# A hybrid decoder layer on 8 cores: blanks in the gate sums, four turned tiles, other raw buffers, first norm by quarters

**Profiler page.** One profiled execution on the slowest core, in us unless ns is written; L12 is line 12 of the kernel. 1 busy time (PEld: TensorE's weight loads), 2 busy tenths in 40 slices (PEclk: granted clock), 3 DMA queues, 4 the chain that ended last, 5 costly groups with the idle time before them and its releaser, 6 DMA issues.

```text
span 332.9 us, 5191 instructions; the slowest of 8 cores (328.0 to 332.9 us)
## 1 busy us (share of the span) xinstructions
PE 312.9 (94%) x1886; PEld 269.1 (81%) x1886; DVE 211.2 (63%) x320; ACT 192.0 (58%) x291; POOL 134.2 (40%) x83
## 2 busy tenths in 40 slices
PE   6999999999999999999998996898999999999991
PEld 6778999888888999989897985676888888886770
DVE  2661668265546572336576538578798888878956
ACT  3665693656535634554344356465777777677750
POOL 4896442829476775945209239652000000000000
PEclk9999999999999999999999999997999999999998
DMA  7997530215823414235001985896799999999901
GB/s 164 340 311 261 193 128 2 63 65 134 227 83 121 133 65 128 69 125 169 20 3 62 289 275 203 271 343 222 208 299 324 338 353 341 309 309 354 355 12 63
DMA packets 18914, 64.37 MB, mean 193 GB/s; under 512 B 2496, under 2 KB 2496, under 8 KB 18888
## 3 DMA queue, kind: packets, MB, share of 16 engines
q1 hardware_dynamic: 18888, 64.03, 59.8%
HBM read 63.46 MB, written 0.56 MB: 192 GB/s over the span
## 4 chain that ended last, share of the span: by engine, by line
PE 54%; DMA 13%; issue 12%; DVE 9%; POOL 5%; ACT 5%; SPq 0%; DVEq 0%; ACTq 0%; POOLq 0%
PE ps L1043 14%; PE ps L1045 14%; PE ps L1044 14%; DMA raw<-w_gu 11%; PE ps L1065 4%; DVE x_t L866 2%; POOL w_lo L656 2%; PE ps L1201 2%; DMA x_raw<-xt 2%; PE ps L1184 2%; ACT w_hi L689 2%; PE ps L1064 1%; DVE y L846 1%; POOL probs L674 1%; ACT x_t L689 1%
## 5 line engine op out<-in xcount | busy, mean ns | idle before, releaser
L656 POOL TENSOR_TENSOR w_lo<-raw,w_hi 128x1024 fp32r<-128x1024 f32 (+1 forms) x22 | 54.5, 2488 | 32.2 <-ACT w_hi L689 31.8
L1043 PE MATMUL ps<-w_hi,x_t 128*128 128x256 f32 (+1 forms) x192 | 54.7, 285 | 0.3 <-DVE v_parts L902 0.2
L1045 PE MATMUL ps<-w_hi,x_t 128*128 128x256 f32 (+1 forms) x192 | 54.0, 281 | 0.0
L1044 PE MATMUL ps<-w_lo,x_t 128*128 128x256 f32 (+1 forms) x192 | 53.8, 280 | 0.0
L689 ACT ACTIVATE w_hi<-raw 128x1024 fp32r<-128x1024 f32 (+1 forms) x36 | 37.6, 1055 | 13.8 <-PE ps L1045 6.5
L866 DVE TENSOR_TENSOR x_t<-raw,x_t 128x1024 fp32r<-128x1024 f32 x27 | 38.0, 1418 | 9.8 <-ACT x_t L689 9.4
L1043 PE MATMUL ps<-x_t,w_hi 128*128 128x512 f32 x96 | 39.3, 410 | 0.9 <-DVE x_t L866 0.6
L1045 PE MATMUL ps<-x_t,w_lo 128*128 128x512 f32 x96 | 37.7, 393 | 0.0
L1044 PE MATMUL ps<-x_t,w_hi 128*128 128x512 f32 x96 | 37.7, 392 | 0.0
L1043 PEld LDWEIGHTS ps<-w_hi,x_t 128*128 128x128 f32 x192 | 36.2, 189 | 1.0 <-DVE v_parts L902 0.9
L1044 PEld LDWEIGHTS ps<-w_lo,x_t 128*128 128x128 f32 x192 | 36.2, 189 | 0.1
(11 more groups left out here) (133 smaller groups left out, 711.4 us busy)
## 6 DMA issues: line engine op xcount, KB each, us to landing
raw<-w_gu SPq DMA_DIRECT2D x22, 512.0 KB, 11.3
raw_late<-w_gu SPq DMA_DIRECT2D x22, 512.0 KB, 11.7
raw<-w_feat SPq DMA_DIRECT2D x16, 512.0 KB, 3.8
raw<-w_down SPq DMA_DIRECT2D x14, 512.0 KB, 10.8
raw<-w_out SPq DMA_DIRECT2D x8, 512.0 KB, 4.4
raw_late<-w_down SPq DMA_DIRECT2D x8, 512.0 KB, 10.6
x_raw<-xt SPq DMA_DIRECT2D x5, 512.0 KB, 10.3
raw<-w_v SPq DMA_DIRECT2D x4, 512.0 KB, 3.3
```

What stands on the lines that cost most here:

```text
L656: pool.tensor_tensor(lo, raw, hi.bitcast(F32), ALU.subtract).then_inc(lo_pool, 1)
L1043: pe.matmul(dst, w[0], v[0], start=first, stop=False)
L1044: pe.matmul(dst, w[0], v[1], start=False, stop=False)
L1045: return pe.matmul(dst, w[1], v[0], start=False, stop=last)
```

**Timings so far.**

| | us |
|---|---|
| three runs, median | 335.54 |
| lowest, highest | 335.39, 343.14 |
| profiled execution, its own time | 334.67 |
| its span, slowest core (the others 328.0 to 331.6) | 332.9 |

**Reference program.**

```python
# D_MODEL = SEQ = 1024, DEPTH = 1, 12 heads x 64 in three kinds, D_FF = 2816, alpha = 2 ** 0.25, f32
def hybrid_mixer(x, w_in, f_bias, conv_w, w_out, rel_bias):
    proj = x @ w_in              # q, k, v of 3 x 4 heads, conv b, c, h (256 each), 4 forget gates
    out_a = stick_breaking_attention(sb_q, sb_k, sb_v)             # heads 0 to 3
    out_b = dilated_window_attention(dl_q, dl_k, dl_v, rel_bias)   # heads 4 to 7
    log_f = log_sigmoid(fx_f + f_bias)
    out_c = forgetting_attention(fx_q, fx_k, fx_v, log_f)          # heads 8 to 11
    # z = q k / 8 + cum[query] - cum[key], cum = cumsum(log_f); causal softmax
    out_d = short_gated_conv(cv_b, cv_c, cv_h, conv_w)
    return concatenate([out_a, out_b, out_c, out_d], axis=-1) @ w_out

def reference(...):
    x = layer_norm(alpha * x + hybrid_mixer(x, ...), ln1_g, ln1_b)
    ffn = (silu(x @ w_gate) * (x @ w_up)) @ w_down
    return layer_norm(alpha * x + ffn, ln2_g, ln2_b)
```

**Change tried.**

- The blanks (keys before the sequence) of heads 8 to 11 are added once to the four rows of cumulated gates on VectorE, no longer to every head's 128 rows on GpSimd. The bias rows of head 10 take the buffer that held the blanks, and heads 9, 10 and 11 load theirs a step or more ahead.
- The four late raw buffers are opened after the scores of heads 8, 9, 10 and 11, and the order in which units take the nine is another.
- The low parts of all output weights, and of one more gate unit, are made by VectorE.
- From tile 16 on, turned probabilities have four places, not two, in PSUM and SBUF, and the steps of the last two pairs are put in another order.
- The first norm is written out by quarters, each turned at once, with the gate products of a quarter between; a few warming matmuls stand behind the first two quarters' turns.
- The core's own rows are loaded with the biases of head 8, the rows of the second norm after the tenth group's silu.

Cut to its core, without blank lines; `pt(n)`, `pt_bank(n)` and `pt_before(n)` give a tile's place in SBUF and PSUM and its place's last holder, `bias_count` the loads into a row so far; `load_rows` loads two rows to all partitions.

```diff
 SLOTS_EARLY = 4
 RAW_EARLY, RAW_LATE = 5, 4
-LATE_OPENED_BY = (10, 10, 10, 11)
+LATE_OPENED_BY = (8, 9, 10, 11)
 X_HALVED = 3
-WARM_START, WARM_LN = 44, 56
+WARM_START, WARM_LN, WARM_TURNS = 44, 56, (10, 8, 0, 0)
 QUANTA = 4
...
                 s += [("soft", hd), ("norm", hd)] + [("gates",)] * (hd == 4)
-                if hd + 2 < 12:
+                if hd + 2 in (6, 7, 8):
                     s.append(("bias", hd + 2))
+                elif hd in (7, 8):
+                    s += [[("bias", 9), ("bias", 10)], [("bias", 11)]][hd - 7]
             s.append(("v", kind, t))
             if kind == 1 and t == 3:
...
     o_halves = [("o", j, nh) for j in range(KC - 2) for nh in range(2)]
-    for sub in range(8):
-        n = 16 + sub
-        s += [("turn", n), ("copy", n)]
-        if sub == 0:
-            s.append(("norm", HEADS - 1))
-        for _ in range((2, 1, 2, 1, 1, 2, 0, 0)[sub]):
+    turns, sums = list(range(16, 24)), list(range(16, 24))
+    for what in LAST_PAIRS.split():
+        if what == "turn":
+            n = turns.pop(0)
+            s += [("turn", n), ("copy", n)] + [("norm", HEADS - 1)] * (n == 16)
+        elif what == "pv":
+            s += weighted(sums.pop(0))
+        else:
             s.append(o_halves.pop(0))
-        if sub:
-            s += weighted(n - 1)
-    s += weighted(23) + o_halves
-    s += [("o", 6), ("o", 7), ("ln1",)]
+    s += o_halves
+    s += [("o", 6), ("o", 7), ("ln1",), ("x1", 0), ("x1", 1), ("x1lo", 0)]
     for g in range(GROUPS):
-        s.append(("gu", g, 0))
         if g:
-            s += [("ht", g - 1)]
-        s += [("gu", g, part) for part in range(1, 4)]
+            s += [("gu", g, 0), ("ht", g - 1)] + [("gu", g, part) for part in range(1, 4)]
+        else:
+            s += [("gu", 0, 0), ("x1", 2), ("x1lo", 1), ("gu", 0, 1), ("x1", 3), ("x1lo", 2), ("gu", 0, 2),
+                  ("x1lo", 3), ("gu", 0, 3)]
         s += [("silu", g)]
         if g:
             s.append(("down", 2 * g - 2))
     return s
+LAST_PAIRS = "turn o turn o pv turn o pv turn o pv o turn pv o o turn turn pv turn o pv pv o pv"
 O_CHUNKS = [0, 1, 2, 3, 6, 7, 4, 5]
 HEADS = 12
...
+def late_raw(i):
+    return (1, 2, 3, 4, 5, 6, 7, 0)[i] if i < 8 else (1, 2, 3, 4, 8, 5, 6, 7, 0)[(i - 8) % 9]
...
             return steps.index((("turn", 18), ("turn", 19), ("copy", 19), ("copy", 21))[u[2]])
-        if u in (("gu", 1, 0), ("gu", 1, 1)):
-            return steps.index(("mix", 5))
+        if u[:2] == ("gu", 1) and u[2] < 2:
+            return steps.index((("pv", 22), ("mix", 5))[u[2]])
         if u[0] in ("gu", "wd"):
-            return max(steps.index(("ln1",)), min(uses[n]) - 9)
...
         slot[n], freed[n] = name, at if at >= 0 else None
-        if 0 <= n - first_late - RAW_EARLY < RAW_LATE:
-            at = max(at, steps.index(("scores", LATE_OPENED_BY[n - first_late - RAW_EARLY])))
+        if n >= first_late and late_raw(n - first_late) >= RAW_EARLY and n - first_late <= LATE_FIRST:
+            at = max(at, steps.index(("scores", LATE_OPENED_BY[late_raw(n - first_late) - RAW_EARLY])))
         at = max(at, last)
...
+def pt_slot(n):
+    return n % 2 if n < 16 else n % 4
...
         return "dve"
     if u[0] == "wo":
-        return "pool" if u[1] % 4 == 2 else "dve"
+        return "dve"
     if u[0] == "gu":
-        return "pool" if u[1] < 2 and u not in (("gu", 0, 0), ("gu", 1, 2)) else "dve"
+        return "pool" if u[1] < 2 and u not in (("gu", 0, 0), ("gu", 1, 2), ("gu", 1, 3)) else "dve"
     return "pool"
...
+        sb(last_pairs, "up_to_rest_1", [P, 12, D])
+        pt_more = sb(last_pairs, "pt_more", [P, 2, 4, 2, P], F32R)
...
+        def bias_slot(hd):
+            return {10: 2, 11: 0}.get(hd, hd % 2)
+        def bias_row(hd):
+            return blank_t[:, :] if bias_slot(hd) == 2 else bias_t[:, bias_slot(hd), :]
+        def bias_count(hd):
+            return 16 * sum(bias_slot(m) == bias_slot(hd) for m in range(4, hd + 1))
...
                     sp.wait_ge(tab_ready, 1)
                     sp.dma_start(tab_scr, rest[0:4, :, :].rearrange("p a n -> p (a n)")[:, 0:TAB])\
                       .then_inc(tab_stored, 16)
-                    sp.dma_start(blank_t[:, :], bass.AP(blank.tensor, S, [[0, P], [1, S]]))\
-                      .then_inc(blank_loaded[0], 16)
+                    sp.dma_start(blank_t[:, :], bass.AP(blank.tensor, 0, [[0, P], [1, S]]))\
+                      .then_inc(blank_loaded, 16)
                 elif what == "bias":
                     hd = a[0]
                     if hd < 6:
                         sp.wait_ge(probs_ready, 4)
                         sp.wait_ge(tab_stored, 16)
+                    elif hd < 10:
+                        sp.wait_ge(z_read_dve, hd - 2 - 4 + 1)
+                    elif hd == 10:
+                        sp.wait_ge(bias_ready, 4)
                     else:
-                        sp.wait_ge(z_read_dve, hd - 2 - 4 + 1)
+                        sp.wait_ge(z_read_dve, 8 - 4 + 1)
                     if hd < 8:
                         src = bass.AP(tab_scr.tensor, (hd - 4) * TAB + TAB - S - P + 1, [[1, P], [1, S]])
                     else:
                         if hd == 8:
-                            sp.wait_ge(bias_ready, 4)
-                            sp.dma_start(blank_t[:, :], bass.AP(blank.tensor, 0, [[0, P], [1, S]]))\
-                              .then_inc(blank_loaded[1], 16)
-                            sp.wait_ge(cum_ready, 1)
+                            sp.wait_ge(cum_ready, 2)
                             sp.dma_start(cum_scr, cum_t[:, :]).then_inc(cum_stored, 16)
                             sp.wait_ge(cum_stored, 16)
+                            sp.dma_start(y[:, :], x_own).then_inc(own_loaded, 16)
                         src = bass.AP(cum_scr.tensor, (hd - 8) * S, [[0, P], [1, S]])
-                    sp.dma_start(bias_t[:, hd % 2, :], src).then_inc(bias_loaded[hd % 2], 16)
-                elif st == ("scores", HEADS - 1):
+                    sp.dma_start(bias_row(hd), src).then_inc(bias_loaded[bias_slot(hd)], 16)
+                elif st == ("turn", 20):
                     sp.wait_ge(z_read_dve, 8)
-                    sp.dma_start(y[:, :], x_own).then_inc(own_loaded, 16)
-                    for k, row in enumerate((ln1_g, ln1_b, ln2_g, ln2_b)):
-                        sp.dma_start(ln_rows[:, k, :], bass.AP(row.tensor, 0, [[0, P], [1, D]]))\
-                          .then_inc(rows_loaded[k // 2], 16)
+                    load_rows(0, (ln1_g, ln1_b))
+                elif st == ("silu", GROUPS - 2):
+                    sp.wait_ge(pv_done, 24)
+                    load_rows(1, (ln2_g, ln2_b))
                 elif what == "ln2":
                     for half in range(2):
...
+                elif what == "blank":
                     hd = a[0]
-                    pool.wait_ge(bias_loaded[hd % 2], 16 * ((hd - 4) // 2 + 1))
-                    pool.wait_ge(blank_loaded[hd >= 8], 16)
-                    pool.tensor_tensor(bias_t[:, hd % 2, :], bias_t[:, hd % 2, :], blank_t[:, :], ALU.add)\
+                    pool.wait_ge(bias_loaded[bias_slot(hd)], bias_count(hd))
+                    pool.wait_ge(blank_loaded, 16)
+                    pool.tensor_tensor(bias_row(hd), bias_row(hd), blank_t[:, :], ALU.add)\
                         .then_inc(bias_ready, 1)
                 elif what == "scan":
...
                 dve.bn_aggr(mv[:, :], stats[:, :, :]).then_inc(ln_stats, 1)
+            def normalised(n, cols, first):
+                g, b = ln_rows[:, 2 * n, cols], ln_rows[:, 2 * n + 1, cols]
+                centred[0] += 1
                 dve.wait_ge(ln_stats, n + 1)
-                for half, cols in enumerate(halves):
-                    dve.scalar_tensor_tensor(out=y[:, cols], in0=y[:, cols], scalar=mv[:, 0:1], in1=g[:, cols],
-                                             op0=ALU.subtract, op1=ALU.mult).then_inc(y_centred, 1)
-                    if half == 0:
-                        dve.wait_ge(ln_std, n + 1)
-                        chain(dve.reciprocal(std[:, 1:2], std[:, 0:1]))
-                    dve.wait_ge(y_centred, 2 * n + half + 1)
-                    parts = 2 - n
-                    for part in range(parts):
-                        at = slice(cols.start + part * HALF // parts, cols.start + (part + 1) * HALF // parts)
-                        dve.scalar_tensor_tensor(out=y[:, at], in0=y[:, at], scalar=std[:, 1:2], in1=b[:, at],
-                                                 op0=ALU.mult, op1=ALU.add).then_inc(ln_done, 1)
+                dve.scalar_tensor_tensor(out=y[:, cols], in0=y[:, cols], scalar=mv[:, 0:1], in1=g,
+                                         op0=ALU.subtract, op1=ALU.mult).then_inc(y_centred, 1)
+                if first:
+                    dve.wait_ge(ln_std, n + 1)
+                    chain(dve.reciprocal(std[:, 1:2], std[:, 0:1]))
+                dve.wait_ge(y_centred, centred[0])
```

(132 more changed lines are left out.)

9 lines of the change are left out of this document (4 added, 5 removed).

**After the run.** The kernel now needs 0.88% more time.

The changed kernel took 338.67 us (median of six runs, 337.44 to 349.75). Against the kernel before, in the same rounds, the ratio is 1.0088 (95% interval 1.0051 to 1.0124): 0.9% or 3.0 us slower. The profiled execution took 338.86 us.

The account below looks back on a forecast made before the run. The prediction took TensorE, busy 94% of the span, to bound the kernel, with TensorE and loads neck and neck after the first norm. Gains of 2.7 + 1.5 + 0.5 = 4.7 us off 335.5 gave 330.8 us, range 326.0 to 335.5.

Parts of the forecast that it names:

- last two pairs of heads: Turning, weighting and output projection there: four turned tiles and VectorE a tile further ahead close most of 4.1 us open, 2.7 us.
- the term put at nothing: Bias adds taken off GpSimd: bring nothing by themselves, as TensorE has other work there; no gain counted.
- 1.5 us for the quarters: First norm: by quarters the first gate product starts some 1.8 us earlier, later quarters paced by VectorE; 1.5 us counted.
- 0.5 us for the clock: Gate products after the first norm: early ones ran at a lower clock and would find it up; 0.5 us.
- Full raw buffers: Start of the feed-forward: buffers expected full, as moved rows free 1.6 MB or 4.9 us of loads, so an earlier start helps.
- The strongest way to a loss that was named: Near the end: second norm's rows before last down weights cost 3.2 us, earlier start waited away, low parts delay tiles; 338 us.

**Why the prediction was wrong.**

The prediction was 330.8 us, 1.4% faster; measured were 338.67 us and a kernel 0.9% slower. In the traces (medians of eight cores) the second norm starts 3.1 us later than before, where 4.7 us earlier was forecast: 4.7 us were lost near 120 us, where nothing was forecast, 3.4 us won in the last two pairs of heads (2.7 forecast), and 1.9 us lost from the end of the output projection to the second norm (2.0 us of gain forecast).

**Main cause.** The change joins the blanks to the four rows of cumulated gates on VectorE, right behind the scan that cumulates them. This addition takes 3.17 us at about 120 us in the program, while GpSimd runs an addition of its own, and the evacuation of values and the reading of head 6's scores stand behind it. TensorE waits with head 7's scores for that reading (2.3 to 3.2 us on the eight cores, 0.3 us or less in the kernel before). Then the granted clock is lower for a while on seven of the eight cores: on core 1 it is 0.56 at 124 to 127 us and 0.87 at 127 to 130 us, between its levels of 1.2 and 2.4 GHz, where it had 1.00 until then. About half of the loss is the wait: core 6, whose clock stayed at 1.00, began the turns of heads 4 and 5 2.4 us later than in the kernel before, the other seven 4.1 to 6.1 us later. With the lower clock and the wait the turns of heads 4 and 5 begin at 133.0 us instead of 128.3, 4.7 us later. With this one addition put behind head 7's softmax it took 1.21 us, the turns began at 128.8 us, the clock stayed at 1.00, and the kernel took 334.33 us, 0.9897 of the kernel before (0.9853 to 0.9941), where the changed kernel had 1.0088. That this addition at this place made the kernel slower is shown. Its size is less sure: the second norm came 3.8 us earlier in the traces, 1.1% of the time, while the ratios differ by 1.9%.

The step that failed is the term put at nothing: the sentence that the bias additions taken off GpSimd "bring nothing by themselves, as TensorE has other work there". It looked at the work that left (four additions of 2.4 us, off the path) and not at the work that came: one of 4x1024 on another engine, at a place where the values' evacuation waits. The trace of the kernel before had the terms: there the scan took 2.4 to 3.4 us beside GpSimd's work, right before the values' low parts and the reading of head 6's scores.

**Last two pairs, forecast at 2.7 us won.** Right, and somewhat low: the stretch from the first turn of heads 8 and 9 to the end of the output projection went from 24.0 to 20.6 us (median of each core's own), and TensorE's wait for the tiles' low parts, which four places for turned tiles instead of two were to close, from 4.3 to 1.2 us on the slowest cores.

**First norm, forecast at 1.5 us for the quarters and 0.5 us for the clock.** The time from the last output product to the first gate product went from 6.6 us on every core to 4.9 us on three, 5.1 to 6.2 us on four and 9.3 us on the slowest core. With the load of the norm's rows put earlier it was 4.9 us on all eight: so the mechanism was right, and its 1.7 us lie near the 1.5 us counted. What held the others back was those rows. The rows' load was issued there at 210 us instead of 198 us in the kernel before, behind loads that wait for splits, and landed at 222 us. With the rows loaded earlier alone the kernel had a ratio of 1.0021 (0.9996 to 1.0046), and no core waited for them; of the 1.3 us by which its second norm came earlier, 1.0 us was there already at the turns of heads 4 and 5, before the rows matter. The half us counted for a higher clock had little to win: over 219 to 240 us the granted clock was below 1.00 (0.92) on three of the eight cores before, and on one after the change. That the change could make a small load the last thing before the norm was not considered.

**Full raw buffers, forecast to let the earlier start through.** They did not let it through. From 228.2 to 237 us the slowest core moved nothing, DMA share 0.00; the kernel before had 0.73 on the same core. Over 219 to 240 us the share was 0.34 to 0.53 on the eight cores, where it had been 0.70 to 0.85. By the new order the first unit of the feed-forward's steady part is split only after the last quarter's low part, so the first raw buffer is loaded again 6.2 us after the first gate product, not 2.9 us after it (232.2 against 228.4 us). From 240 to 305 us the loads run at a share of 0.99 to 1.00. From that refill to the second norm it takes 93.1 us in the kernel before and 92.9 us in the changed one, which speaks for the refill, and not the first product, setting the end. The stretch from the first gate product to the second norm grew from 96.0 to 99.4 us; a part of that is the last quarters of the norm, which now lie in it, and from the end of the output projection the growth is 1.9 us (102.6 to 104.5). With the whole norm before the gate products the first refill came 2.5 us earlier, the stretch was 97.4, the second norm came 2.0 us earlier, and the ratio was 1.0003 (0.9974 to 1.0033). That the refill is the reason is argued from these times: a run that was to refill earlier with the quarters kept slowed VectorE's norm beside GpSimd's splits, took 341.52 us and decides nothing. The forecast asked whether the loads were ahead when the stage began; it should have asked when the first buffer is given back.

The strongest way to a loss that was named, the second norm's rows among the last weights, played a small part at most: they were issued right behind the last weights (310.4 against 310.1 us on the slowest core), and that last load took 12.1 us to land where it had taken 11.8 before on the same core. No run took these rows away, so their price stays open. So does what is left once the addition is moved, the norm is whole and its rows are loaded earlier: from the first gate product to the second norm that kernel took 97.4 us, 1.4 us over the kernel before, while its ratio, 0.9916 (0.9887 to 0.9944), was no better than with the addition moved alone.

The changed kernel itself did not run beside the experiments; all are compared through the kernel before. Differences of 0.7% to 0.9% between two of them, as for the earlier rows and the whole norm, are therefore weaker than the 1.9% of the moved addition.

**What to carry to other kernels.**

Price the work that a change brings at the place where it lands: what runs on the neighbour engine at that moment and what stands behind it in the same engine's queue, even if it is one small instruction and the work taken away (here four additions of 2.4 us or more) is much longer. Where the loads pace a stage, as here, an earlier first product gave nothing while the first buffer was given back no earlier; count from the first refill, not from the first product. When loads are reordered in one queue, look at what each small one now waits behind.

**What the runs showed of the hardware.**

VectorE instructions with two inputs from SBUF took much longer while GpSimd worked: the same 4x1024 addition 3.15 to 3.18 us on all eight cores beside GpSimd's addition and 1.21 us elsewhere; a quarter of the norm (128x256) 2.17 to 2.45 us instead of 0.48; the gate scan 2.28 to 3.89 us. It goes both ways: GpSimd's 2.38 us addition took 3.92 us when it started under the scan. The one that starts first keeps its time: put behind head 7's softmax, the addition began at 127.10 us and took 1.21 us, while GpSimd's product of probabilities, begun at 127.26, took 2.81 us where it takes 1.89 us. The times fit instructions that wait for each other whole: in the changed kernel the addition began at 119.78 us, GpSimd's ended at 121.87, and 1.07 to 1.08 us after GpSimd's, on all eight cores, the addition was done. The Trainium skill, "SBUF — State Buffer", section "Who interferes with whom", says that a VectorE instruction with two SBUF inputs contends with a GpSimd instruction that reads SBUF, and its section "SBUF: two separate sides" says that the one that starts first holds the shared ports for its whole length and the other is fully blocked; the traces agree. The copy of the gate rows out of PSUM, with one input, kept its 1.21 us on every core beside GpSimd's work.

Where TensorE's granted clock fell, it fell late in the wait of 2 to 3 us or behind it: on core 1 it was 1.00 at 121 to 124 us, with TensorE busy for 1.20 of the 3 us, and 0.56 in the next 3 us. Cores 0 and 4 were at 0.50, the 1.2 GHz level, over all of 127 to 130 us. Such a wait does not always bring it: core 6 waited 2.3 us and kept 1.00, and with the rows loaded earlier five cores kept it behind waits of 1.8 to 2.9 us. With 0.3 us of waiting it stayed at 1.00 on all eight cores.
